# One core of Trainium2: a streaming encoder step with the tiles of its state-space half projected first

**Trace summary.** The page is one execution under the profiler, slowest core; times in us unless marked ns, Lnnn a source line. Parts: engine busy times, 40 slices in busy tenths (PEclk is TensorE's granted clock), DMA queues, the critical chain, the costliest instruction groups (busy, mean ns, idle before and its releaser), DMA issues.

```text
span 3102.9 us, 44270 instructions
## 1 busy us (share of the span) xinstructions
PE 2956.0 (95%) x18093; PEld 2876.9 (93%) x18093; DVE 1562.6 (50%) x1766; ACT 749.7 (24%) x1177; POOL 757.1 (24%) x318
## 2 busy tenths in 40 slices
PE   7896989999899999999999999999999999999997
PEld 7794778899899999999999999989989999999996
DVE  7663644545554444445455433545554554454444
ACT  5113333422331111111113111233241111111112
POOL 2110341511242221212224122332232212212123
PEclk9998999999999999999999999999989999999998
DMA  8127332211011111111111111111101111111111
GB/s 288 46 82 184 109 112 87 69 48 41 27 41 48 47 41 47 43 45 47 41 48 42 48 48 41 41 62 48 47 28 48 43 45 47 41 47 46 42 47 64
DMA packets 69132, 187.41 MB, mean 60 GB/s; under 512 B 7328, under 2 KB 25120, under 8 KB 67760
## 3 DMA queue, kind: packets, MB, share of 16 engines
q1 hardware_dynamic: 53680, 161.25, 16.0%
q10 hardware_dynamic: 15360, 24.87, 2.4%
HBM read 167.49 MB, written 21.61 MB: 61 GB/s over the span
## 4 chain that ended last, share of the span: by engine, by line
PE 88%; DVE 6%; ACT 2%; DMA 2%; issue 1%; SPq 1%; ACTq 0%; POOL 0%; POOLq 0%; DVEq 0%
PE PS L965 28%; PE PS L966 27%; PE PS L967 27%; PE PS L1105 1%; ACT HH L1898 1%; ACT SB L1778 0%; DVE HL L753 0%; PE PS L1282 0%; DMA WK<-in_w 0%; PE PS L1006 0%; DMA scratch_uj<-UJ 0%; PE PS L1142 0%; PE PS L1117 0%; DVE XL L453 0%; SPq L1475 0%
## 5 line engine op out<-in xcount | busy, mean ns | idle before, releaser
L965 PE MATMUL PS<-XH,WH 128*128 128x354 f32 x3504 | 1148.8, 328 | 35.1 <-ACT KVS L1667 7.7
L966 PE MATMUL PS<-XL,WH 128*128 128x354 f32 x3504 | 1141.9, 326 | 0.0
L967 PE MATMUL PS<-XH,WL 128*128 128x354 f32 x3504 | 1141.6, 326 | 0.0
L1513 POOL TENSOR_TENSOR WL<-WR,WH 128x1024 fp32r<-128x1024 f32 x216 | 528.0, 2445 | 2019.7 <-ACT WH L1612 2019.6
L965 PEld LDWEIGHTS PS<-XH,WH 128*128 128x128 f32 x3504 | 664.8, 190 | 40.9 <-issue 12.4
L966 PEld LDWEIGHTS PS<-XL,WH 128*128 128x128 f32 x3504 | 667.3, 190 | 1.7
L967 PEld LDWEIGHTS PS<-XH,WL 128*128 128x128 f32 x3504 | 662.7, 189 | 0.0
L1612 ACT ACTIVATE WH<-WR 128x1024 fp32r<-128x1024 f32 x216 | 228.9, 1060 | 1477.5 <-PE PS L967 1472.3
L965 PE MATMUL PS<-HH,WH 128*128 128x354 f32 x1614 | 528.8, 328 | 7.7 <-DVE HL L753 7.7
L966 PE MATMUL PS<-HL,WH 128*128 128x354 f32 x1614 | 524.2, 325 | 0.0
L967 PE MATMUL PS<-HH,WL 128*128 128x354 f32 x1614 | 521.9, 323 | 0.0
(11 more groups left out here) (327 smaller groups left out, 2809.9 us busy)
## 6 DMA issues: line engine op xcount, KB each, us to landing
WR<-in_w SPq DMA_DIRECT2D x224, 512.0 KB, 3.3
WK<-in_w SPq DMA_DIRECT2D x16, 512.0 KB, 6.8
XR<-in_x ACTq DMA_DIRECT2D x8, 531.0 KB, 7.2
X<-in_x SPq DMA_DIRECT2D x8, 531.0 KB, 7.6
out_y<-X SPq DMA_DIRECT2D x8, 531.0 KB, 3.3
WX<-in_w SPq DMA_DIRECT2D x8, 512.0 KB, 7.2
CM<-scratch_cm SPq DMA_DIRECT2D x2, 2048.0 KB, 7.6
scratch_uj<-UJ SPq DMA_DIRECT2D x1, 2128.0 KB, 13.5
```

The source lines that it names most:

```text
L965: pe.matmul(out, h, rh, start=start, stop=False)
L966: pe.matmul(out, h, rl, start=False, stop=False)
L967: return pe.matmul(out, l, rh, start=False, stop=stop)
L1513: pool.tensor_tensor(WL[:, s, :], WR[:, s, :], WH[:, s, :].bitcast(F32), ALU.subtract).then_inc(w_lo, 1)
```

**Starting point.**

| what | before |
|---|---|
| time, median of 3 runs | 3104.26 us (3103.17 to 3105.19) |
| the profiled execution's own time | 3105.0 us |
| its span | 3102.9 us |
| granted TensorE clock, mean | 0.978 of full speed |
| PE busy | 2956.0 us (95%) |
| DVE busy | 1562.6 us (50%) |
| ACT busy | 749.7 us (24%) |
| POOL busy | 757.1 us (24%) |
| DMA | 187.41 MB, mean 60 GB/s |

**Task.**

```python
# before the layers: keys and values of the memory tokens, for both layers
kv = einsum('bmd,lde->lbme', mem_prompt, xattn_wkv)
# layer 0
h = rms_norm(x, norm_mix[0])
proj = h @ w_in_even                       # u: 512 columns, q: 512, k: 128, v: 128
q, k = rope(q, pos), rope(k, pos)
# mixer A: diagonal complex state space, 32 groups x 16 channels, 64 states each
a_bar = exp(lam * dt)
b_bar = ((a_bar - 1) / lam)[..., None] * b
hs[t] = a_bar * hs[t-1] + einsum('gh,gph->gp', u[t], b_bar)
y_a = real(einsum('gp,ghp->gh', hs[t], c)) + d * u[t]   # then GELU and a gate
# mixer B: attention over a band of chunks, 8 query heads, 2 key heads
y_b = softmax(mask(q @ k.T / 8), sinks) @ v
x = x + concat([y_a, y_b]) @ w_out_even
```

**Modification.** The four `u` tiles move from the end of the projection to its start, and the write of `scratch_uj` and the eight loads of `UG` move from the SP queue, after the projection, to the ACT queue, during it. The parameter work on DVE is assigned to other tiles: the first powers ahead of tile 0, the rotations behind `u0` and `u1`, and so on. The split of all 16 "kv" weight blocks is on DVE (four were on POOL), with the splits of the normalised input between them and the sums of squares after them; the squares get eight buffers instead of two. After the projection the order is: transposes of the input weights, the 64 input products, then all attention rounds, with `kv_pair` 0 in round 1 instead of round 2. The transposes use two PSUM banks instead of four.

```diff
@@ -37,8 +37,8 @@
-KV_DVE = 12
-NORM_AT = (5, 6, 8, 9, 10, 11, 12, 13)
+KV_PACED = 12
+NORM_AT = (2, 4, 5, 6, 7, 8, 9, 11)
@@ -63,7 +63,7 @@
-INP = ["k", "v", "Rk", "q0", "VT", "q1", "Rq0", "q2", "Rq1", "q3", "Rq2", "u0", "Rq3", "u1", "u2", "u3"]
+INP = ["u0", "u1", "u2", "u3", "k", "v", "Rk", "q0", "VT", "q1", "Rq0", "q2", "Rq1", "q3", "Rq2", "Rq3"]
@@ -158,18 +158,18 @@
-        SQN = place("SQN", [P, 2, TW], offset=er_off)
+        SQN = place("SQN", [P, KT, TW], offset=16512)
+        q_off = arena + 4 * 4 * CK * CC
+        put = region(q_off, q_off + 4 * 4 * TW)
-        T4 = place("T4", [P, 16, 8, 16], offset=hh_off)
-        KR, DD = put("KR", [P, 512]), put("DD", [16, 512])
+        KR = place("KR", [P, 512], offset=q_off + 4 * (16 * P + 2 * 256 + 2 * 512))
+        DD = place("DD", [16, 512], offset=end - 4128)
...
@@ -383,7 +383,7 @@
-                if spent[0] >= 1300 and low[0] < KV_DVE:
+                if spent[0] >= 1300 and low[0] < KV_PACED:
@@ -444,10 +444,6 @@
-            while low[0] < KV_DVE:
-                kv_low(low[0])
-                low[0] += 1
@@ -464,23 +460,31 @@
+            split = 0
+            for n in range(low[0] - 1, N0["inp"]):
+                if n >= low[0]:
+                    kv_low(n)
+                while split < KT and NORM_AT[split] + 4 <= n:
+                    norm_lo("inp", split)
+                    split += 1
+            assert split == KT
+            low[0] = N0["inp"]
             do_sum = chain(n_sum["inp"])
-            for m in range(KT):
-                norm_lo("inp", m)
-                if m == 1:
-                    do_sum(dv.tensor_tensor(RSTD[:], SQN[:, 0, :], SQN[:, 1, :], ALU.add))
-                elif m:
-                    do_sum(dv.tensor_tensor(RSTD[:], RSTD[:], SQN[:, m % 2, :], ALU.add))
+            do_sum(dv.tensor_tensor(RSTD[:], SQN[:, 0, :], SQN[:, 1, :], ALU.add))
+            for m in range(2, KT):
+                do_sum(dv.tensor_tensor(RSTD[:], RSTD[:], SQN[:, m, :], ALU.add))
             assert mark["inp"] == do_sum.count[0]
             zero = chain(zeroed)
-            dv.wait_ge(kv_copy, 16)
-            dv.wait_ge(tile_done, N0["inp"])
-            for s in kv_out:
-                dv.wait_ge(s, 16)
-            zero(dv.memset(KB[:, 0:P], 0.0))
-            zero(dv.memset(KB[:, 1312:1408], 0.0))
-            zero(dv.memset(VB[:, 0, :], 0.0))
-            mark["Z"] = zero(dv.memset(VB[:, 10, :], 0.0))
+            def zero_pads():
+                dv.wait_ge(kv_copy, 16)
+                for s in kv_out:
+                    dv.wait_ge(s, 16)
+                zero(dv.memset(KB[:, 0:P], 0.0))
+                zero(dv.memset(KB[:, 1312:1408], 0.0))
+                zero(dv.memset(VB[:, 0, :], 0.0))
+                mark["Z"] = zero(dv.memset(VB[:, 10, :], 0.0))
...
@@ -575,13 +579,22 @@
+            first_powers()
...
+                if x == "Rk":
                     dv.wait_ge(mix_ld, 96)
+                    dv.wait_ge(*iact.at("u3S"))
+                if x == "Rq3":
+                    dv.wait_ge(tm_out, 16 * CK)
+                if x == "q3":
+                    dv.wait_ge(small_out, 64)
+                    dv.wait_ge(tile_done, T0["inp"] + INP.index("VT") + 1)
+                    mark["KS"] = zero(dv.memset(KS[:], 0.0))
@@ -592,12 +605,9 @@
-                    if t == 1:
-                        dv.wait_ge(small_out, 64)
-                        dv.wait_ge(tile_done, T0["inp"] + INP.index("VT") + 1)
-                        mark["KS"] = zero(dv.memset(KS[:], 0.0))
                     zero(dv.memset(UJ[:, t, :, NCK:NCK + 1], 0.0))
-                    dv.wait_ge(*(ivec.at("rotS_k") if t == 0 else iact.at(f"u{t - 1}S")))
+                    if t:
+                        dv.wait_ge(*iact.at(f"u{t - 1}S"))
@@ -612,27 +622,23 @@
-                if x == "k":
-                    first_powers()
-                elif x == "v":
-                    rotations((1, 2, 4, 8, 16))
+                if x == "u0":
+                    rotations((1, 2, 4, 8, 16, 32))
+                elif x == "u1":
+                    mark["E"] = rotations((64,))
+                    zero_pads()
+                elif x == "u2":
+                    input_weights()
+                elif x == "u3":
+                    powers_re()
+                elif x == "k":
+                    powers_im()
                 elif x == "Rk":
-                    rotations((32,))
+                    readout_re()
                 elif x == "q0":
-                    mark["E"] = rotations((64,))
-                elif x == "q1":
-                    input_weights()
-                elif x == "q2":
-                    powers_re()
-                elif x == "q3":
-                    powers_im()
-                elif x == "Rq3":
-                    readout_re()
-                elif x == "u1":
                     readout_im()
-                elif x == "u2":
+                elif x == "Rq0":
                     impulse_rows()
@@ -669,16 +675,13 @@
-            att(0, 0, kind=0, values=False)
-            att(1, 1)
-            att(2, 0)
...
-            for k in (3, 4, 5):
+            att(0, 0, kind=0, values=False)
+            for k in (1, 2, 3):
@@ -688,7 +691,9 @@
-                att(6 + half, half)
+                att(4 + half, half)
+            for k in (6, 7):
+                att(k, k % 2)
@@ -1020,9 +1025,9 @@
-                        b = 4 + (4 * ri + tq) % 4
-                        if 4 * ri + tq >= 4:
-                            pe.wait_ge(par_act, 4 * ri + tq - 3)
+                        b = 6 + tq % 2
+                        if 4 * ri + tq >= 2:
+                            pe.wait_ge(par_act, 4 * ri + tq - 1)
@@ -1063,7 +1068,7 @@
-                if x == "u1":
+                if x == "q1":
...
@@ -1156,15 +1159,11 @@
-            att(0, 0, values=False)
             transposes()
             pe.wait_ge(par_act, 8)
-            att(1, 1, vb=values(0))
-            att(2, 0, vb=values(1), pair=0)
-            pe.wait_ge(ssm_ld, 48)
             pe.wait_ge(ug_in, 128)
-            pe.wait_ge(*ab_act.at("YB", 1))
+            for x in ("sin_q2", "sin_q3"):
+                pe.wait_ge(*ivec.at(x))
@@ -1174,11 +1173,14 @@
+            att(0, 0, values=False)
             pe.wait_ge(ssm_copy, 32)
+            for k in (1, 2):
+                att(k, k % 2, vb=values(k - 1), pair=k - 1)
             for k in range(3, 8):
-                att(k, k % 2, vb=values(k - 1), pair=k - 2)
-            att(8, 0, nq=DEC, vb=values(7), pair=6)
-            att(9, 1, scores=False, vb=values(9), pair=7)
+                att(k, k % 2, vb=values(k - 1), pair=k - 1)
+            att(8, 0, nq=DEC, vb=values(7), pair=7)
+            att(9, 1, scores=False, vb=values(9))
@@ -1468,11 +1470,6 @@
-            sp.wait_ge(*iact.at("u3S"))
-            sp.dma_start(a["uj"].rearrange("(t g) c j k -> (g c) t (j k)", g=8), UJ[:].rearrange("p t j c -> p t (j c)")).then_inc(uj_out, 16)
-            sp.wait_ge(uj_out, 16)
-            for r in range(CK):
-                sp.dma_start(UG[16 * (7 - r):16 * (7 - r) + 16, :, :], a["uj"].rearrange("g c j k -> j c g k")[r]).then_inc(ug_in, 16)
@@ -1531,11 +1528,7 @@
-            pool.wait_ge(w_lo, KV_DVE)
-            for n in range(KV_DVE, N0["inp"]):
-                raw, h, l = kv_slot(n % 4)
-                pool.wait_ge(w_hi, n + 1)
-                pool.tensor_tensor(l, raw, h.bitcast(F32), ALU.subtract).then_inc(w_lo, 1)
+            pool.wait_ge(w_lo, N0["inp"])
@@ -1620,9 +1613,7 @@
-                    if m >= 2:
-                        act.wait_ge(n_sum[q], max(1, m - 2))
-                    act.activation(SQN[:, m % 2, :], XR[:, m, :], ACT.Square).then_inc(n_act[q].sem, 1)
+                    act.activation(SQN[:, m, :], XR[:, m, :], ACT.Square).then_inc(n_act[q].sem, 1)
@@ -1673,7 +1664,7 @@
-                                   PS[:, 4 + k % 4, :], ACT.Copy).then_inc(par_act, 1)
+                                   PS[:, 6 + k % 2, :], ACT.Copy).then_inc(par_act, 1)
@@ -1691,15 +1682,14 @@
-            for t, nm in ((BR, "b_re"), (BI, "b_im")):
-                act.dma_start(t[:], a[nm]).then_inc(b_ld, 16)
...
+            for t, nm in ((BR, "b_re"), (BI, "b_im")):
+                act.dma_start(t[:], a[nm]).then_inc(b_ld, 16)
@@ -1718,18 +1708,21 @@
-                if x == "q2":
+                if x == "u3":
...
-                if x == "u1":
-                    act.wait_ge(*ivec.at("rot_q3"))
+                if x == "q0":
+                    act.wait_ge(uj_out, 16)
+                    for r in range(CK):
+                        act.dma_start(UG[16 * (7 - r):16 * (7 - r) + 16, :, :], a["uj"].rearrange("g c j k -> j c g k")[r]).then_inc(ug_in, 16)
+                if x == "q1":
+                    act.wait_ge(par_vec, mark["C"])
                     act.dma_start(DD[:], a["d_diag"]).then_inc(d_ld, 16)
-                if x == "u3":
-                    act.wait_ge(par_vec, mark["C"])
...
```

(40 more changed lines are left out.)

**Outcome.** New time over old: 0.9848, so faster.

The changed kernel takes 3057.07 us (median; 3051.61 to 3058.75), the kernel before 3103.72 us beside it (3100.69 to 3105.19): ratio 0.9848, 95% interval 0.9831 to 0.9865, so 46.7 us less.

A forecast was written before the change was run, and what follows sets the result against it. Kernel taken as bound by TensorE nearly everywhere, the change acting in the first 310 us, where matmuls wait; 18 + 4 + 5 = 27 us, so 3104 - 27 = 3077 us, between 3060 and 3094 us.

The forecast's parts named there:

- The waits that the forecast counted: After the projection: PE stands 15.3 us for WK and 7.3 us for KS; some 5 us of WK's wait expected to stay.
- Behind the projection, forecast 18 us: After the projection: u tiles' memory trip hidden, input products and transposes run during WK loads; 22.6 - 5 = about 18 us gained.
- Ahead of the projection, forecast 5 us: Before the projection: DVE's sums of squares leave the chain, taken behind the weight splits with POOL off them; some 5 us.
- In the projection, forecast 4 us: In the projection: first powers fill a DVE wait, rotations move between first tiles; perhaps 4 of 13 us idle go.
- The rival: POOL's late rotations stall DVE before attention round 4, earlier normalisation stalls ACT on its input; near 3112 us; slower 0.06.

**Why the gain was nearly double the forecast.**

The kernel gained 46.7 us where 27 were forecast. The main cause is the stage behind the projection, 29.2 us of the span (200.0 to 170.8): the u tiles make their trip through memory while the projection still runs, so the `WK` loads no longer queue behind it, and the input products and the transposes fill the time in which `KS` is made and `WK` lands. With the trip alone put back the kernel lost 39 us. The second cause is the stage ahead of the projection, where eight buffers of squares alone measured 12.8 us.

The waits that the forecast counted went, as it said. Two of its steps failed. It summed idle time and put no price on the granted clock, which gave 8.6 us; and its term for the stage ahead of the projection was 5 us where that stage gave 10.7, because it missed how far ACT's waits reached. By stages, measured against forecast: 29.2 against 18 behind the projection, 9.0 against 4 in it, 10.7 against 5 ahead of it, and 1.8 given back by the rest of the program, for which it had nothing.

**Behind the projection, forecast 18 us.** The mechanism was right, the size was not. The forecast took PE's waits for `WK` (15.3 us) and `KS` (7.3 us, for the keys of the first attention round) as gone but for 5 us left of `WK`. Nothing was left of `WK`, since its loads were issued 6.4 us after the projection and needed after 23.8 us; 1.6 us were left of `KS`: 21.0 us instead of 18. Smaller waits gave 1.6 more, 22.6 us of idle time in all. The larger miss is a term that the sum did not have: PE's work in that stage took 155.4 instead of 162.0 us for the same instructions, because the granted clock was 0.98 instead of 0.92 once the holes were gone. The forecast quoted a clock of 0.80 in 233 to 310 us and put no price on it.

The forecast put the wait for `KS` down to DMA issues on ACT ahead of its copy, and in the kernel before that was so. The change moves those issues away, but it also moves the last query tile to the end of the projection: with the order alone put back PE again waited 6.7 us for `KS`, now behind DVE's rotation of that tile. So it is the work moved in front that covers this wait.

**Trip and order only together.** The forecast summed the hidden trip and the reordering as if they were one thing. Put back one at a time, the stage takes 210.4 us with the trip late (3095.85 us for the kernel), 182.2 us with scores first (3064.91), 195.7 us with both (3079.31), against 170.8. The early trip is the enabling part: with it the order gives 11.4 us (7.8 by the medians of the times); without it the order costs 14.7 (16.5), since PE then stands 38 us in front of the products. With scores first the early trip is worth 13.5 us. The kernel before stood at 200.0 us, not at 195.7: there the trip itself started only 11.8 us behind the projection, after the store of the impulse table, instead of 5.5, and `WK` was waited for 15.3 instead of 11.8 us.

**Ahead of the projection, forecast 5 us.** This step failed by the link that it did not name. The forecast saw the sums of squares on DVE in the chain of waits and expected their new place behind the weight splits, and POOL's absence, to help. What carried their delay to PE was ACT: with two buffers it waited 10.2 us for the sums before it could write the next square, and came late with the copies out of PSUM for which PE waited 10.4 us, 7.7 of them ahead of tile 0. Eight buffers alone, with DVE's order and POOL's part as they were, let tile 0 start at 59.4 instead of 70.1 us, as in the full change, and gave 12.8 us. With the whole stage put back the changed kernel lost 8 us by the medians, 11 by the ratios. POOL had a part in the kernel before: the sum that ended ACT's wait of 3.68 us had taken 3.48 us beside POOL, where one without it took 1.26. With eight buffers such operations stayed slow and cost nothing; whether POOL's absence alone would have cured the wait was not run.

The size was off for a second reason, the clock: behind the 7.7 us hole tile 0 ran at a granted clock of 0.80 and took 14.4 us, behind a hole of 0.8 us at 1.00 and 11.9 us. In the kernel before the clock was 0.50 from 66 to 76 us, in the hole and behind it, and 1.00 from 78 us on. The Trainium skill ("TensorE: Matmul & The Clock Gate", section "What's actually happening") says that the idle array falls to the lower of two clocks, 1.2 of 2.4 GHz; the trace agrees, the mean of 0.80 over tile 0 being a stretch at either level.

**In the projection, forecast 4 us.** The stretch from tile 0's start gave 9.0 us, of which 2.6 are tile 0's clock just told; from tile 0's end to the projection's end it went from 147.9 to 141.4 us, 6.4 less. PE's idle time in the stretch fell from 15.0 to 8.0 us. Right in kind: the first powers filled a wait of DVE. With them put back behind tile 0 the projection ended 8.2 us later in the profile, yet the kernel was only 3 us slower by the medians and 5 by the ratios; that term is not settled closer than 3 to 8 us.

**The rival.** Told was 3112 us, a figure without a sum, if DVE stood waiting for POOL's rotations in front of round 4 and ACT for its input. Neither shows: from 212 to 384 us DVE has no wait for POOL, and ahead of the projection ACT has none for the input.

**What is left.** 10.7 + 9.0 + 29.2 - 1.8 = 47.1 us of span, of which 8.6 are PE's busy time on the same matmuls (2956.0 to 2947.4 us), put down to the clock, and 38.5 idle time. The forecast was of idle time alone.

**What to carry to other kernels.**

A wait at which an engine stands is read one step further: ask what else that engine's program holds behind it. ACT's 10 us of waiting for a buffer cost PE 10 us on copies that had nothing to do with the squares, and more buffers cured it without a faster producer. Where a transfer is to be hidden and its consumer moved ahead, price both together; here the products ahead of the scores, without the early trip, lost 14.7 us of the stage. And where matmuls stand behind holes, add to the holes the clock: the same work took 6.6 us less in one stage and 2.6 in one tile.

**What the hardware showed beside.**

The granted clock falls also inside continuous work. In the changed kernel it was 1.00 from 146 to 158 us and 0.50 from 160 to 172 us, though PE was busy for 11.56 and 12.00 of these 12 us each. The fall lies in the impulse matmuls, 32 columns wide and without a gap between them, which run from 156.2 to 167.9 us; behind them the projection's tiles of 354 columns follow, and from 172 us on the clock was 1.00 again. Over 156 to 168 us the mean is 0.60:

```profile
156.00:168.00 12.00, 11.85 (x65) 11.85 (x65) 10.20 (x5) 1.17 (x2) 2.24 (x1) 0.60 1.22 117
```

and 0.72 over the same work with only the stage ahead of the projection put back, where they began 11.6 us later:

```profile
168.00:180.00 12.00, 12.00 (x76) 12.00 (x76) 9.84 (x4) 1.17 (x2) 1.88 (x1) 0.72 1.23 115
```

They took 401 ns in the median in the first and 276 ns in the second, and from the wait for `VTT` to the projection's end it was 3.5 us less in the second. With the trip alone put back they also took 276 ns in the median, with the changed kernel's own program and timing up to there (the wait for `VTT` ended at 140.9 us, the projection 68.1 us later instead of 71.6). Of the six profiles with this order of tiles four show the 401 and two the 276 ns. So 3.5 us of difference between two profiles of this kernel can be clock alone.

An operation of DVE can be held up by one of POOL, and the time shows as DVE's busy time. In the kernel before, first POOL's split, then DVE's sum beside it and a sum without it:

```profile
60.21 2.38 POOL L1513 TENSOR_TENSOR WL<-WR,WH 128x1024 fp32r<-128x1024 f32 x1 [1.02 <-ACT WH L1612]
```

```profile
60.24 3.48 DVE L473 TENSOR_TENSOR RSTD<-RSTD,SQN 128x1062 f32<-128x1062 f32 x1
64.99 1.26 DVE L473 TENSOR_TENSOR RSTD<-RSTD,SQN 128x1062 f32<-128x1062 f32 x1
```

The sum that began 0.03 us behind POOL's operation took 3.48 us, the one without it 1.26: longer by 2.22 us, about POOL's 2.38. The Trainium skill ("SBUF — State Buffer", section "Who interferes with whom") says that a DVE instruction with two SBUF inputs contends with a GpSimd instruction that reads SBUF, and calls the ports that the two share an exclusive lock; the trace agrees.
